# Bias and gate rows of an odd decoder layer spread by TensorE matmuls instead of VectorE additions and broadcast DMAs

### What is the reference?

```python
def chunk_mlp(u, v, ln_g_d, ln_b_d, sg_w, sg_b):
    B, T, _ = v.shape
    vn = layer_norm(v, ln_g_d, ln_b_d)
    L = CHUNK_D if T % CHUNK_D == 0 else T          # CHUNK_D = 128
    nc = T // L
    w = jnp.where(jnp.tril(jnp.ones((L, L), dtype=bool)), sg_w[:, :L, :L], 0.0)
    vg = vn.reshape(B, nc, L, G_D, W_D // G_D)      # G_D = 4 groups, W_D = 512
    s = jnp.einsum('gts,bcsgd->bctgd', w.astype(vn.dtype), vg) + sg_b[:, :L].T[:, :, None]
    return u * s.reshape(B, T, W_D).astype(u.dtype), vn

# odd_sublayer
    h, c, n, m = mlstm(heads(q), heads(k) * (DH_C ** -0.5), heads(v), ig, lf, c0, n0, m0)
    y_c = jax.nn.sigmoid(o_pre) * h.reshape(B, T, W_C).astype(x.dtype)
    y_d, vn = chunk_mlp(u_d, v_d, ln_g_d, ln_b_d, sg_w, sg_b)
    y_m = mem_attend(q_m, mem_k, mem_v)
```

### What was edited?

The rows `m` and `g` no longer go through HBM. For each chunk, TensorE multiplies a column of the identity, repeated 128 times as stationary operand, with the 32 rows in SBUF, once for each head, which leaves each wanted row on all 128 partitions of PSUM banks 4 and 5; VectorE reads them there. The bias of the chunk-MLP is kept on one partition and brought into the PSUM bank by a matmul with a row of ones, ahead of the four group matmuls, which accumulate on it; VectorE's addition is dropped.

```diff
-        sg_b = keep("sg_b", [P, 512])
+        sg_b = keep("sg_b", [1, 512])
...
+        sg_bs = keep("sg_bs", [1, 4, NB, TS])
...
# dve_chunk_weights
+            dve.tensor_copy(sg_bs[:, :, :, :], sg_b[0:1, :].rearrange("p (g t) -> p g t", g=4)[:, :, 0:TS].unsqueeze(
+                2).to_broadcast([1, 4, NB, TS])).then_inc(sg_rdy, 1)
...
# pe_chunk
             if n < NT:
+                pe.matmul(bank(b), ones[0:1, :], sg_b[0:1, :], start=True, stop=False, skip_group_check=True)
                 for g in range(4):
                     mm = pe.matmul(ps[:, b, g * P:g * P + P], vd[:, n, g * P:g * P + P], sg_w[:, g, :],
-                                   start=True, stop=True)
+                                   start=False, stop=(g == 3), skip_group_check=True)
             else:
-                pe.wait_ge(sg_rdy, 1)
+                pe.wait_ge(sg_rdy, 2)
+                pe.matmul(ps[:, b, 0:P], ones[0:1, :], sg_bs[:, :, :, :].rearrange("p g b t -> p (g b t)"),
+                          start=True, stop=False, skip_group_check=True)
                 for g in range(4):
                     mm = pe.matmul(ps[:, b, g * SM:g * SM + SM], vd_s[:, g * P:g * P + P],
-                                   sg_ws[:, g, :, :].rearrange("p b t -> p (b t)"), start=True, stop=True)
+                                   sg_ws[:, g, :, :].rearrange("p b t -> p (b t)"), start=False,
+                                   stop=(g == 3), skip_group_check=True)
...
# dve_chunk_out
-            zz = ps[:, 5 + n % 2, 0:4 * w]
-            if n < NT:
-                v.then(dve.tensor_tensor(zz, zz, sg_b[:, :], ALU.add))
-            else:
-                zb = zz.rearrange("p (g b t) -> p g b t", g=4, t=TS)
-                v.then(dve.tensor_tensor(zb, zb, sg_b[:, :].rearrange("p (g t) -> p g t", g=4)[:, :, 0:TS].unsqueeze(
-                    2).to_broadcast([P, 4, NB, TS]), ALU.add))
             dve.wait_ge(z_free, ZI[SLOTS_IN1[CHUNK1 + 17 + n]])
             out = mx[:, 4:8, n * P:n * P + w]
-            dve.tensor_tensor(out, out, zz.rearrange("p (g t) -> p g t", g=4),
+            dve.tensor_tensor(out, out, ps[:, 5 + n % 2, 0:4 * w].rearrange("p (g t) -> p g t", g=4),
                               ALU.mult).then_inc(sg_done, 1)
...
# pe_lstm_front
             mm.then_inc(ml_a, 1)
+            for b, rows in ((4, g_m), (5, g_g)):
+                for h in range(HC):
+                    r = h * NT + c
+                    mm = pe.matmul(ps[:, b, h * P:h * P + P], ident[0:SM, r:r + 1].to_broadcast([SM, P]),
+                                   rows[:, 0:P], start=True, stop=True)
+                mm.then_inc(ml_a, 1)
             for b, t in ((6, Z1_K), (7, Z1_V)):
...
# act_lstm_front
-            act.wait_ge(ml_a, 3 * c + 3)
+            act.wait_ge(ml_a, 5 * c + 5)
...
# dve_lstm_front
-            dve.wait_ge(gate_in, 256 + 32 * (c + 1))
-            dve.scalar_tensor_tensor(m_w[:, :, :], m_w[:, :, :], -1.0, masks[:, 1, :].unsqueeze(1).to_broadcast([P, HC, P]),
+            dve.wait_ge(ml_a, 5 * c + 2)
+            dve.scalar_tensor_tensor(m_w[:, :, :], heads(4), -1.0, masks[:, 1, :].unsqueeze(1).to_broadcast([P, HC, P]),
                                      ALU.mult, ALU.add).then_inc(ml_w, 1)
-            dve.tensor_tensor(m_q[:, :, :], z1[:, Z1_Q:Z1_Q + HC, tok_of(c)], m_q[:, :, :], ALU.mult).then_inc(ml_d, 1)
-            dve.wait_ge(ml_a, 3 * c + 2)
+            dve.wait_ge(ml_a, 5 * c + 3)
+            dve.tensor_tensor(m_q[:, :, :], z1[:, Z1_Q:Z1_Q + HC, tok_of(c)], heads(5), ALU.mult).then_inc(ml_d, 1)
+            dve.wait_ge(ml_a, 5 * c + 4)
...
# GpSimd's queue
-            gp.dma_start(sg_b[:, :], x["sg_b"].rearrange("a g t -> (a g t)").partition_broadcast(P)).then_inc(sg_in, 16)
+            gp.dma_start(sg_b[:, :], x["sg_b"].rearrange("a g t -> a (g t)")).then_inc(sg_in, 16)
...
             gp.wait_ge(ga_v, 5)
-            for n, g in enumerate((g_m, g_g)):
-                gp.dma_start(rows_d[n], g[:, 0:P]).then_inc(if_out, 16)
...
-            gp.wait_ge(if_out, 48)
-            for c in range(NT):
-                if c == 0:
-                    gp.wait_ge(ms_done, 16)
-                    gp.wait_ge(ma_done, 2 * NT)
-                else:
-                    gp.wait_ge(ml_d, 6 * c)
-                    gp.wait_ge(ml_b, 2 * c - 1)
-                for n, rows in enumerate((m_w, m_q)):
-                    gp.dma_start(rows[:, :, :], rows_d[n].rearrange("(h c) t -> c h t", c=NT)[c].partition_broadcast(P)
-                                 ).then_inc(gate_in, 16)
```

More of the change, by code:

```diff
@@ L1911, in pe_chunk, with dve_chunk_out @@
             if n < NT:
+                pe.matmul(bank(b), ones[0:1, :], sg_b[0:1, :], start=True, stop=False, skip_group_check=True)
                 for g in range(4):
                     mm = pe.matmul(ps[:, b, g * P:g * P + P], vd[:, n, g * P:g * P + P], sg_w[:, g, :],
-                                   start=True, stop=True)
+                                   start=False, stop=(g == 3), skip_group_check=True)
             else:
-                pe.wait_ge(sg_rdy, 1)
+                pe.wait_ge(sg_rdy, 2)
+                pe.matmul(ps[:, b, 0:P], ones[0:1, :], sg_bs[:, :, :, :].rearrange("p g b t -> p (g b t)"),
+                          start=True, stop=False, skip_group_check=True)
                 for g in range(4):
                     mm = pe.matmul(ps[:, b, g * SM:g * SM + SM], vd_s[:, g * P:g * P + P],
-                                   sg_ws[:, g, :, :].rearrange("p b t -> p (b t)"), start=True, stop=True)
+                                   sg_ws[:, g, :, :].rearrange("p b t -> p (b t)"), start=False,
+                                   stop=(g == 3), skip_group_check=True)
             mm.then_inc(sg_z, 1)
-        def dve_chunk_out(dve, v, n):
+        def dve_chunk_out(dve, n):
             w = P if n < NT else SM
             dve.wait_ge(sg_z, n + 1)
-            zz = ps[:, 5 + n % 2, 0:4 * w]
-            if n < NT:
-                v.then(dve.tensor_tensor(zz, zz, sg_b[:, :], ALU.add))
-            else:
-                zb = zz.rearrange("p (g b t) -> p g b t", g=4, t=TS)
-                v.then(dve.tensor_tensor(zb, zb, sg_b[:, :].rearrange("p (g t) -> p g t", g=4)[:, :, 0:TS].unsqueeze(
-                    2).to_broadcast([P, 4, NB, TS]), ALU.add))
             dve.wait_ge(z_free, ZI[SLOTS_IN1[CHUNK1 + 17 + n]])
             out = mx[:, 4:8, n * P:n * P + w]
-            dve.tensor_tensor(out, out, zz.rearrange("p (g t) -> p g t", g=4),
+            dve.tensor_tensor(out, out, ps[:, 5 + n % 2, 0:4 * w].rearrange("p (g t) -> p g t", g=4),
                               ALU.mult).then_inc(sg_done, 1)
@@ L2444, in dve_in1_side @@
             if 17 <= n <= 17 + NT:
-                dve_chunk_out(dve, v, n - 17)
+                dve_chunk_out(dve, n - 17)
             if 10 <= n < 16:
@@ L2454, in build @@
         x1d = nc.dram_tensor("x1", (P, KX, TOK), F32, kind="Internal").ap()
-        rows_d = nc.dram_tensor("rows", (2, SM, P), F32, kind="Internal").ap()
         gates_d = nc.dram_tensor("gates", (8, TOK), F32, kind="Internal").ap()
@@ L2514, in _ @@
                 if u == 72:
-                    sp.wait_ge(ml_a, 3 * NT)
+                    sp.wait_ge(ml_a, 5 * NT)
                     sp.wait_ge(ml_c, 4 * NT + 2)
```

### Where does the old version spend its time?

One profiled execution on the slowest core, in us unless ns is written; L12 is line 12 of the kernel. 1 busy time (PEld: TensorE's weight loads), 2 busy tenths in 40 slices (PEclk: granted clock), 3 DMA queues, 4 the chain that ended last, 5 costly groups with the idle time before them and its releaser, 6 DMA issues.

```text
span 1551.4 us, 24057 instructions
## 1 busy us (share of the span) xinstructions
PE 1447.8 (93%) x9876; PEld 1280.8 (83%) x9876; DVE 788.4 (51%) x1452; ACT 577.4 (37%) x1030; POOL 51.1 (3%) x86
## 2 busy tenths in 40 slices
PE   5999999999999878999998999999999999999993
PEld 5988999866566556658997889899999989999992
DVE  3475643163545555554686224323444457645673
ACT  3057322145545454442355033312544114312343
POOL 1000000000000000000000200000010001000000
PEclk9999999999999999999999999999999899999996
DMA  5110032220001042744565320213333212115552
GB/s 202 43 41 28 28 110 94 69 91 13 1 1 55 1 123 76 208 133 151 163 204 186 126 95 28 64 36 66 70 59 63 77 62 67 52 40 169 165 185 74
DMA packets 53311, 136.60 MB, mean 88 GB/s; under 512 B 6873, under 2 KB 30698, under 8 KB 52434
## 3 DMA queue, kind: packets, MB, share of 16 engines
q1 hardware_dynamic: 46114, 111.45, 22.8%
q0 software_dynamic: 7088, 23.61, 6.0%
HBM read 121.53 MB, written 13.50 MB: 87 GB/s over the span
## 4 chain that ended last, share of the span: by engine, by line
PE 53%; DVE 3%; issue 3%; ACT 2%; POOL 0%; DVEq 0%; POOLq 0%; ACTq 0%
PE ps L537 9%; PE ps L539 9%; PE ps L538 9%; PE ps L591 4%; PE ps L593 4%; PE ps L592 4%; PE ps L1619 2%; PE ps L1128 1%; PE ps L1644 1%; DVE ln_sq L768 1%; PE ps L2236 1%; PE ps L1372 1%; PE ps L1396 1%; PE ps L2250 0%; PE ps L1676 0%
## 5 line engine op out<-in xcount | busy, mean ns | idle before, releaser
L537 PE MATMUL ps<-x_hi,w_hi 128*128 128x352 f32 x1416 | 472.2, 333 | 22.7 <-DVE w_lo L487 20.1
L539 PE MATMUL ps<-x_hi,w_lo 128*128 128x352 f32 x1416 | 458.0, 323 | 0.0
L538 PE MATMUL ps<-x_lo,w_hi 128*128 128x352 f32 x1416 | 457.7, 323 | 0.0
L537 PEld LDWEIGHTS ps<-x_hi,w_hi 128*128 128x128 f32 x1416 | 268.6, 190 | 32.0 <-DVE w_lo L487 20.4
L538 PEld LDWEIGHTS ps<-x_lo,w_hi 128*128 128x128 f32 x1416 | 269.6, 190 | 2.4 <-issue 1.0
L539 PEld LDWEIGHTS ps<-x_hi,w_lo 128*128 128x128 f32 x1416 | 268.4, 190 | 0.0
L481 ACT ACTIVATE w_hi<-w_raw 128x1024 fp32r<-128x1024 f32 (+1 forms) x107 | 123.3, 1153 | 304.5 <-PE ps L539 194.2
L487 DVE TENSOR_TENSOR w_lo<-w_raw,w_hi 128x1024 fp32r<-128x1024 f32 (+1 forms) x107 | 143.4, 1341 | 65.6 <-ACT w_hi L481 64.9
L591 PE MATMUL ps<-mx_hi,w_hi 128*128 128x352 f32 x480 | 158.1, 329 | 1.5 <-DVE mx_lo L678 1.2
L593 PE MATMUL ps<-mx_hi,w_lo 128*128 128x352 f32 x480 | 155.2, 323 | 0.0
L592 PE MATMUL ps<-mx_lo,w_hi 128*128 128x352 f32 x480 | 154.7, 322 | 0.0
(11 more groups left out here) (453 smaller groups left out, 1857.4 us busy)
## 6 DMA issues: line engine op xcount, KB each, us to landing
w_raw<-in_w_out SPq DMA_DIRECT2D x48, 640.0 KB, 3.9
w_raw<-in_w_in SPq DMA_DIRECT2D x59, 512.0 KB, 3.7
page<-in_cache_mla SPq DMA_DIRECT2D x128, 144.0 KB, 2.6
kvs<-in_mem_cache SPq DMA_DIRECT2D x16, 512.0 KB, 5.5
x_res<-in_xT SPq DMA_DIRECT2D x24, 176.0 KB, 2.3
x<-x_next POOLq DMA_DIRECT2D x3, 1408.0 KB, 8.2
x_res<-x SPq DMA_DIRECT2D x24, 176.0 KB, 2.3
out_y<-res POOLq DMA_DIRECT2D x3, 1408.0 KB, 5.9
```

What stands on the lines that cost most here:

```text
L537: pe.matmul(out, w_hi[:, u % 2, kk], x_hi[:, k, chunk(c)], start=(k == 0), stop=False)
L538: pe.matmul(out, w_hi[:, u % 2, kk], x_lo[:, k, chunk(c)], start=False, stop=False)
L539: mm = pe.matmul(out, w_lo[:, u % 2, kk], x_hi[:, k, chunk(c)], start=False, stop=(k == KX - 1))
```

### What were the times without the change?

| what | value |
|---|---|
| median of 3 runs | 1552.33 us (1552.2 to 1553.12) |
| profiled execution, its time / its span | 1553.12 us / 1551.4 us |
| TensorE matmul busy | 1447.8 us, 93% |
| VectorE busy | 788.4 us, 51% |
| ScalarE busy | 577.4 us, 37% |
| GpSimd busy | 51.1 us, 3% |
| granted TensorE clock, mean | 0.979 |

### What happened to the run time?

Run time went up by 1.8%.

The changed kernel takes 1580.94 us (median of 4, 1580.4 to 1581.9) against 1552.72 us (median of 4 timed beside it): 28.2 us more. The ratio is 1.018, with a 95% interval of 1.0167 to 1.0195. The forecast was 1574.4 us with a range up to 1577.5; the direction was right, the size was too small by 6.5 us.

The account below looks back on a forecast made before the run. The prediction took TensorE, fully busy in both stages, to bound the kernel: 14.2 us for the mLSTM rows, 7.7 us and 0.2 us for the bias make 22.1 us on 1552.3, so 1574.4 us, range 1571.0 to 1577.5.

Parts of the forecast that it names:

- TensorE pays in full: Windows 1060:1200 and 1340:1390, TensorE always busy: work added to it is paid in full, work taken off VectorE or DMA gains nothing.
- No new wait for VectorE: Last mLSTM chunk: VectorE's front starts some 1 to 2 us later, yet TensorE should not have to wait for its product.
- The clock does not drop: Granted clock stays 1.00 in both stages; the risk was a drop like the 0.89 of 1200:1260, giving near 1580 us.
- Rows do not make a pass shorter: Added matmuls: fewer rows save no time; two 32-row, 512-column passes took 0.96 us, eight 128-row, 128-column passes 0.89 us.
- The sum: Whole kernel: the added TensorE matmuls cost 22.1 us, taking it from 1552.3 to 1574.4 us.
- The term for the mLSTM: Eight mLSTM chunks: 16 added passes of 32-row matmuls each, 1.78 us a chunk, 14.2 us in all.
- The term for the bias: Eight chunk-MLP chunks: a one-row, 512-column matmul each at 0.96 us, 7.7 us in all, plus 0.2 us for the last short one.

### Why the forecast of 1574 us was right in direction and too small

**TensorE pays in full: right.** The step said that TensorE is full where the change acts, so that everything added to it lengthens the kernel and nothing taken from VectorE or the DMA queue shortens it. TensorE was and stayed busy in every microsecond of both stages. The VectorE additions and the sixteen broadcast loads that went away gave nothing visible: with 128 rows in the added matmuls, a chunk of the mLSTM grew by 1.79 us, as long as its 16 added passes take, and a chunk of the chunk-MLP by 0.85 us, where the added pair takes 0.86. The kernel took 28.2 us more (1552.7 to 1580.9).

**No new wait for VectorE: right.** The step said that VectorE's work on a chunk starts 1 to 2 us later and is still ready in time. VectorE now waits 0.95 us for TensorE. In the last mLSTM chunk its product is ready at 1208.67 + 0.68 = 1209.35 us and TensorE takes it up at 1211.73. Counted from the start of the chunk, that is ready 1.3 us later and taken up 2.1 us later than before.

**The clock does not drop: right.** The forecast named a fall of the clock as its risk, with a time near 1580 us. The granted clock is 1.00, the 2.4 GHz level, in both stages after the change. That the measured 1580.9 us lies near that figure is chance: the cause was another.

**Rows do not make a pass shorter: right.** The step took a pass of few rows (each f32 matmul runs as two passes) to be as long as one of 128 rows. A block of eight 32-row passes took 1.08 us and a block of 16 took 1.98 us, so eight of them cost 0.90 us more, and eight passes with 128 rows took 0.89 us. The Trainium skill, on its page "TensorE: Matmul & The Clock Gate", in the section "Why this matters for your kernels", says that a single matmul of 32 rows takes the time of one with 128. For the passes by themselves the trace agrees.

**The sum: too small, in both of its large terms.** It counted the passes and left out what it costs to change from 128-row weights to weights with fewer rows and back. The work next to the added matmuls in the eight chunks has 128 rows, so each new group of matmuls brought two such changes a chunk:

- The term for the mLSTM was 16 passes, 1.78 us a chunk and 14.2 us in all. It measured 2.12 us a chunk (16.40 to 18.52) and 17.0 us.
- The term for the bias was 0.96 us a chunk and 7.7 us in all. It measured 1.26 us a chunk (4.73 to 5.98) and 10.1 us. The 0.96 us was the distance between two starts, for a pair of 32-row, 512-column passes that other 32-row work followed. In the chain of waits that pair takes 1.05 us, as the one-row pair does, and the bare pair takes 0.86 us. So the term held about half of the change to few rows (0.10 of 0.19 us) and nothing of the change back (0.20 us).

These two terms account for 8 x (2.12 - 1.78) + 8 x (1.26 - 0.96) = 5.1 of the 6.5 us between the forecast and the measured time. 0.4 us are the kernel before, which took 1552.7 and not 1552.3 us beside the changed one, and about 1 us is not assigned.

The mechanism behind the larger cost is that a weight load is not hidden across such a change. Between matmuls of 128 rows the load runs while the matmul ahead of it does; behind the one-row bias matmul TensorE's weight-load path stood still for 0.76 us, and the load began only 0.07 us before the passes were over. With the bias brought in by a matmul of 128 rows, with the same columns and the same result, the load began 0.59 us before the passes were over, and the chunk fell from 5.98 to 5.58 us. With the mLSTM rows padded to 128 rows as well, the loads at both ends of its block began 0.27 and 0.28 us ahead instead of 0.07, its chunk fell from 18.52 to 18.19 us, and the kernel took 1573.7 us. With the same 32-row matmuls put in two blocks instead of one, the chunk rose to 18.81 us. In order: no change of the row count 18.19, two 18.52, four 18.81 us. One change costs 0.15 to 0.20 us, which is about as long as one weight load lasts in the profile (0.19 us). With the bias alone at 128 rows the kernel's time did not show the gain (1580.5 us, 1574.5 to 1581.5); that case rests on the chunk step.

So the main cause of the slowdown is the added passes on a TensorE that had no idle time: 8 x 1.79 + 8 x 0.85 = 21.1 us of 28.2, by the chunks with 128 rows against before (18.19 - 16.40 and 5.58 - 4.73). The changes of the row count are 8 x 0.33 + 8 x 0.41 = 5.9 us (18.52 - 18.19 and 5.98 - 5.58, the latter 0.41 before rounding). The short bias matmul at the end adds 0.2 us. About 1 us is not assigned; the four timed runs of the changed kernel spread over 1.5 us, and all its executions over 3.2 us (1579.4 to 1582.6).

The Trainium skill, on the same page, in the section "The mechanism", says in its list of what overlaps that a weight load overlaps matmuls in flight only when its row group differs. The paragraph ahead of that list also lets a load go ahead when it targets the background weight buffer. This case goes against the first sentence and is in line with the second: loads of 128-row weights overlap 128-row matmuls throughout (the load path is busy 139.82 of 140 us in the mLSTM stage before). The overlap is lost where the row count changes, between operands that both begin at partition 0. The measurement decides here.

With the mLSTM part alone the kernel took 1570.4 us, near the 1552.7 + 17.0 = 1569.7 us of its chunk steps, and its chunks took 18.52 and 4.73 us. So the steps show no cost that the parts share.

### What carries over to other kernels?

Where TensorE is full, a matmul in place of a DMA or a VectorE operation costs its whole passes, however few rows it has: price it by columns and passes. Then look at what stands next to it: if its weights have fewer rows than its neighbours', add a gap on each side (here 0.33 to 0.41 us for the pair), keep such matmuls in one block, or give them the neighbours' row count with zeros or a one-hot operand. That cost nothing extra in the passes here, but it takes the memory of 128 partitions, and it did not save the change: with both parts at 128 rows the kernel still took 1573.7 us against 1552.7. When a duration is taken from a similar row of the profile, ask what came behind that row too.

### What did the runs show that was not expected?

A weight load does not pass the matmuls ahead of it when the row count changes: between 128-row work, the one-row bias matmul's own load was preceded by 0.22 us of idle time and the 128-row load behind it by 0.76 us (0.24 us with a bias matmul of 128 rows). A change between one row and 32 rows showed no idle time in the end chunk of the changed kernel (weight loads; start us, us):

```profile
1413.26 0.29 PEld L1921 LDWEIGHTS ps<-sg_bs,ones 1*128 1x128 f32 x2 [0.22 <-issue]
1413.48 0.97 PEld L1924 LDWEIGHTS ps<-sg_ws,vd_s 32*128 32x128 f32 x8
1414.49 0.19 PEld L538 LDWEIGHTS ps<-x_hi,w_hi 128*128 128x128 f32 x1
```

The load of line 1924 (32 rows) starts 0.27 us before the one-row passes end (1413.48 against 1413.75 in the chain), as far ahead as between matmuls of 128 rows in the mLSTM chunk. So it may not be the row count itself that decides: the runs changed 128 rows against 32 and against one, and nothing between. The change from one to 32 rows was seen once, and no run tested it.
